# Adding the two halves of the light experts' gate and up products on ACT and DVE instead of PE

### What is the reference?

```python
def _swiglu(h, w_gate, w_up, w_down):
    return (jax.nn.silu(h @ w_gate) * (h @ w_up)) @ w_down

def _moe_swiglu(h, router_w, router_b, w_gate, w_up, w_down):
    t = h.reshape(B * S, D)                       # 256 x 1024
    logits = (t @ router_w).astype(jnp.float32) + router_b.astype(jnp.float32)
    top_logits, top_idx = lax.top_k(logits, TOP_K)            # 2 of 8
    gates = jax.nn.softmax(top_logits, axis=-1)
    combine = jnp.einsum('tk,tke->te', gates, jax.nn.one_hot(top_idx, N_EXPERTS, ...))
    y = jnp.zeros_like(t)
    for e in range(N_EXPERTS):                    # hidden width 3584 each
        y = y + combine[:, e:e + 1] * _swiglu(t, w_gate[e], w_up[e], w_down[e])
    return y.reshape(B, S, D)
```

### What does the change do?

ACT now copies only rows 64 to 127 of the gate product and of the up product, and writes them to rows 0 to 63 of GS and US. DVE adds rows 0 to 63 of PSUM to them in place. The silu and the product of silu and up read these sums in SBUF and cover 64 rows; rows 64 to 127 of ESIG and EH aren't written by light steps. The two matmuls per step against FOLD are gone, and the low half of the hidden values takes the transposed columns 0 to 63. The fold of a light expert's output (fold_y) stays on PE.

```diff
             def light_gate(step, done):
...
-                    act.wait_ge(foldg_done, step)
-                nc.scalar.activation(GS[:, :], PS[:, 0], ACT.Copy).then_inc(gs_copied, 1)
+                    act.wait_ge(egs_done, l_event(step - 1) + 1)
+                nc.scalar.activation(GS[0:HC, :], PS[HC:CAP, 0], ACT.Copy).then_inc(gs_copied, 1)
...
-                    act.wait_ge(foldu_done, step)
-                nc.scalar.activation(US[:, :], PS[:, 1], ACT.Copy).then_inc(us_copied, 1)
+                    act.wait_ge(eh_done, l_event(step - 1) + 1)
+                nc.scalar.activation(US[0:HC, :], PS[HC:CAP, 1], ACT.Copy).then_inc(us_copied, 1)
 
             def light_silu(step):
-                act.wait_ge(foldg_done, step + 1)
+                act.wait_ge(gsum_done, step + 1)
                 act.wait_ge(eh_done, l_event(step))
-                nc.scalar.activation(ESIG[:, :], PS[:, 0], ACT.Silu).then_inc(egs_done, 1)
+                nc.scalar.activation(ESIG[0:HC, :], GS[0:HC, :], ACT.Silu).then_inc(egs_done, 1)
...
+            def light_gate_sum(step):
+                dve.wait_ge(gs_copied, step + 1)
+                nc.vector.tensor_tensor(GS[0:HC, :], PS[0:HC, 0], GS[0:HC, :], ALU.add).then_inc(gsum_done, 1)
+
             def light_mult(step):
-                dve.wait_ge(foldu_done, step + 1)
+                dve.wait_ge(us_copied, step + 1)
+                link(nc.vector.tensor_tensor(US[0:HC, :], PS[0:HC, 1], US[0:HC, :], ALU.add))
                 dve.wait_ge(egs_done, l_event(step) + 1)
                 dve.wait_ge(et_done, l_event(step))
-                nc.vector.tensor_tensor(EH[:, :], PS[:, 1], ESIG[:, :], ALU.mult).then_inc(eh_done, 1)
+                nc.vector.tensor_tensor(EH[0:HC, :], US[0:HC, :], ESIG[0:HC, :], ALU.mult).then_inc(eh_done, 1)
...
-                lo_units(b + 10, 2)
+                lo_units(b + 10, 1)
+                light_gate_sum(ls)
+                lo_units(b + 11, 1)
...
-            def fold_gate(step):
-                pe.wait_ge(gs_copied, step + 1)
-                nc.tensor.matmul(PS[:, 0], FOLD[:, :], GS[:, :], start=True, stop=True).then_inc(foldg_done, 1)
-
-            def fold_up(step):
-                pe.wait_ge(us_copied, step + 1)
-                nc.tensor.matmul(PS[:, 1], FOLD[:, :], US[:, :], start=True, stop=True).then_inc(foldu_done, 1)
...
-                fold_gate(ls)
...
-                fold_up(ls)
```

More of the change, by code:

```diff
@@ L235, in hybrid_encoder @@
         gs_copied, us_copied = sem("gs_copied"), sem("us_copied")
-        foldg_done, foldu_done = sem("foldg_done"), sem("foldu_done")
+        gsum_done = sem("gsum_done")
         xgd_done, accd_done, xgs_in = sem("xgd_done"), sem("accd_done"), sem("xgs_in")
@@ L1484, in heavy_hidden_lo @@
                                         ALU.subtract).then_inc(etl_done, 1)
+            def light_gate_sum(step):
+                dve.wait_ge(gs_copied, step + 1)
+                nc.vector.tensor_tensor(GS[0:HC, :], PS[0:HC, 0], GS[0:HC, :], ALU.add).then_inc(gsum_done, 1)
             def light_mult(step):
-                dve.wait_ge(foldu_done, step + 1)
+                dve.wait_ge(us_copied, step + 1)
+                link(nc.vector.tensor_tensor(US[0:HC, :], PS[0:HC, 1], US[0:HC, :], ALU.add))
                 dve.wait_ge(egs_done, l_event(step) + 1)
                 dve.wait_ge(et_done, l_event(step))
-                nc.vector.tensor_tensor(EH[:, :], PS[:, 1], ESIG[:, :], ALU.mult).then_inc(eh_done, 1)
+                nc.vector.tensor_tensor(EH[0:HC, :], US[0:HC, :], ESIG[0:HC, :], ALU.mult).then_inc(eh_done, 1)
             def light_hidden_lo(step):
                 dve.wait_ge(eth_done, l_event(step) + 1)
-                nc.vector.tensor_tensor(EHTS[:, :, HC:CAP], PS[:, 4].rearrange("p (c s) -> p c s", s=CAP)[:, :, HC:CAP],
+                nc.vector.tensor_tensor(EHTS[:, :, HC:CAP], PS[:, 4].rearrange("p (c s) -> p c s", s=CAP)[:, :, 0:HC],
                                         EHTS[:, :, 0:HC].bitcast(f32), ALU.subtract).then_inc(etl_done, 1)
@@ L1549, in _ @@
             light_hidden_lo(ls - 1)
-            lo_units(END + 4, 4)
+            lo_units(END + 4, 2)
+            light_gate_sum(ls)
+            lo_units(END + 6, 2)
             light_mult(ls)
@@ L1553, in _ @@
             light_hidden_lo(ls)
-            lo_units(END + 10, 3)
+            lo_units(END + 10, 1)
+            light_gate_sum(ls + 1)
+            lo_units(END + 11, 2)
             light_mult(ls + 1)
@@ L2002, in light_in, with light_down @@
                 last.then_inc(used, 1)
-            def light_down(step, up_between=None):
+            def light_down(step):
                 n, p = light_of(step)
@@ L2010, in light_down @@
                 for h in range(2):
-                    if h == 1 and up_between is not None:
-                        fold_up(up_between)
                     wh, wl = next_unit(2)
@@ L2114, in _ @@
             light_in(4, 1)
-            fold_gate(ls + 1)
-            light_down(ls, ls + 1)
+            light_down(ls)
             hidden_t(l_event(ls + 1))
```

### What did one profiled run look like?

How to read it: one execution, slowest core, us unless ns; L and a number is a source line. 1 busy time by engine, 2 the same in 40 slices (tenths; PEclk the granted TensorE clock), 3 DMA queues, 4 the chain that set the end, 5 groups by cost and what they waited for, 6 DMA issues and landing times.

```text
span 1421.4 us, 15846 instructions
## 1 busy us (share of the span) xinstructions
PE 1364.3 (96%) x6116; PEld 1086.9 (76%) x6116; DVE 1123.2 (79%) x868; ACT 932.0 (66%) x775; POOL 55.6 (4%) x42
## 2 busy tenths in 40 slices
PE   8999988999999889999999999999999999999986
PEld 6888866888876778777777777777777777777764
DVE  5444566555457777999999999999899999899976
ACT  5444453444335456887787888787787887878773
POOL 0000001000000000010010010010010001000000
PEclk9999999999999979999999999999999999999999
DMA  9655405555545458999999999999999999999991
GB/s 370 267 180 179 175 30 188 207 181 190 175 164 203 178 220 311 405 407 418 397 399 421 394 407 414 408 401 410 396 406 419 409 395 409 407 403 413 412 377 77
DMA packets 65086, 448.58 MB, mean 316 GB/s; under 512 B 7585, under 2 KB 7729, under 8 KB 12656
## 3 DMA queue, kind: packets, MB, share of 16 engines
q1 hardware_dynamic: 60912, 434.20, 77.4%
q0 software_dynamic: 4096, 13.33, 3.1%
HBM read 441.74 MB, written 6.55 MB: 315 GB/s over the span
## 4 chain that ended last, share of the span: by engine, by line
PE 77%; DVE 18%; ACT 3%; issue 1%; DMA 1%; SPq 0%; ACTq 0%; DVEq 0%
PE PS L1579 19%; PE PS L1581 18%; PE PS L1580 18%; DVE LOE L1405 6%; PE PS L1999 5%; DVE LOD L1405 5%; PE PS L2000 5%; PE PS L2018 2%; PE PS L2019 2%; PE PS L2031 2%; PE PS L2035 1%; PE PS L1587 1%; PE PS L1908 1%; ACT HI L820 1%; DVE LOD L1049 1%
## 5 line engine op out<-in xcount | busy, mean ns | idle before, releaser
L820 ACT ACTIVATE HI<-RAW 128x2048 fp32r<-128x2048 f32 x248 | 462.6, 1917 | 6.2 <-PE PS L1581 6.2
L1405 DVE TENSOR_TENSOR LOD<-RAW,HI 128x2048 fp32r<-128x2048 f32 x124 | 280.4, 2287 | 18.4 <-ACT HI L820 18.3
L1049 DVE TENSOR_TENSOR LOD<-RAW,HI 128x2048 fp32r<-128x2048 f32 x71 | 162.6, 2291 | 159.5 <-ACT HI L622 159.4
L1405 DVE TENSOR_TENSOR LOE<-RAW,HI 128x2048 fp32r<-128x2048 f32 x124 | 279.0, 2285 | 7.2 <-ACT HI L820 7.2
L622 ACT ACTIVATE HI<-RAW 128x2048 fp32r<-128x2048 f32 x71 | 135.9, 1914 | 193.1 <-PE PS L1581 187.9
L1999 PE MATMUL PS<-HI,XES 128*128 128x512 f32 x448 | 184.0, 411 | 12.5 <-DVE LOE L1405 7.9
L1579 PE MATMUL PS<-HI,XEH 128*128 128x512 f32 x448 | 187.5, 418 | 0.0
L1581 PE MATMUL PS<-HI,XEL 128*128 128x512 f32 x448 | 175.2, 391 | 0.0
L820 ACT ACTIVATE HI<-EXTRA 128x2048 fp32r<-128x2048 f32 x82 | 157.3, 1918 | 0.0
L1579 PE MATMUL PS<-HI,XTH 128*128 128x512 f32 (+1 forms) x384 | 147.9, 385 | 3.9 <-DVE XTL L1060 3.9
L1581 PE MATMUL PS<-HI,XTL 128*128 128x512 f32 (+1 forms) x384 | 146.2, 381 | 0.0
(11 more groups left out here) (249 smaller groups left out, 2196.5 us busy)
## 6 DMA issues: line engine op xcount, KB each, us to landing
RAW<-in_we SPq DMA_DIRECT2D x254, 1024.0 KB, 7.8
EXTRA<-in_we SPq DMA_DIRECT2D x82, 1024.0 KB, 7.9
RAW<-in_w SPq DMA_DIRECT2D x71, 1024.0 KB, 4.9
RAW<-in_w SPq DMA_DIRECT2D x3, 512.0 KB, 8.4
acc_rows<-X POOLq DMA_DIRECT2D x3, 512.0 KB, 4.5
MTF<-in_memt SPq DMA_DIRECT2D x4, 256.0 KB, 6.9
XTF<-in_xt SPq DMA_DIRECT2D x1, 1024.0 KB, 14.1
X<-in_x SPq DMA_DIRECT2D x1, 1024.0 KB, 19.8
```

The costliest lines, as they stand in the source:

```text
L820: nc.scalar.activation(HI[:, split_slot(o)], raw_buf(n), ACT.Copy).then_inc(hi_done, 1)
L1049: nc.vector.tensor_tensor(LOD[:, u % RD], RAW[:, u % R], HI[:, u % RD].bitcast(f32), ALU.subtract).then_inc(lo_done, 1)
L1405: nc.vector.tensor_tensor(lo_slot(split_slot(o)), raw_buf(n), HI[:, split_slot(o)].bitcast(f32), ALU.subtract).then_inc(lo_done, 1)
```

### How fast was the old version?

| what | value |
|---|---|
| time, median of 3 | 1422.54 us |
| the profiled execution's own time | 1423.24 us |
| its span | 1421.4 us |
| PE busy | 1364.3 us, 96% |
| DVE busy | 1123.2 us, 79% |
| ACT busy | 932.0 us, 66% |
| ending chain by engine | PE 77%, DVE 18%, ACT 3% |
| DMA queue 1 | 434.20 MB, 77.4% of 16 engines' span |

### What did the forecast say?

With PE no longer the limit, DVE was taken to bound the kernel: 53 us idle less 37 added gives 16, less some 9 kept gives 7 us, so 1415.5 us, 8 times in 10 between 1407 and 1427.

### Did it help?

The kernel now needs 1.1% less time.

The changed kernel takes 1409.04 us (median of 4 runs, 1407.14 to 1409.92) where the kernel before takes 1422.91 us (median of 4, 1422.36 to 1424.46). The ratio is 0.9892, with a 95% interval from 0.9878 to 0.9905: the kernel became faster by 13.9 us, twice the 7 us that were forecast.

What follows compares the result with a forecast made beforehand.

Steps and rivals of the forecast that it cites:

- PE sets the pace: In the 28 weight-streaming steps PE was taken as the limit, busy 59.97 of 60 us in one stretch, 58.85 in another.
- 56 folds free 48 us: Two folds per step leave PE, each holding the chain of waits 0.86 us; 56 of them free 48 us of PE.
- DVE's idle time 53: DVE's idle time over 28 steps of 30 us, about 6.5%, near 53 us, which the change could at most use up.
- an added load of 37: Work landing on DVE: two more operations per step and a stop before the product, 1.3 us a step, 37 in all.
- 9 of idle time kept: Gathers and ACT's in-order copies of finished experts were to keep some 9 us of DVE's idle time.
- 1.30 us a step: DVE's addition per step: two 512-wide operations reading PSUM at 0.61 us each, plus an estimated 0.1 us stop.
- most of DVE's idle time hung on PE: DVE's idle time, such as 1.00 us before a low half, mostly hung on PE; with PE ahead most would go.
- the feared case: Strongest way to slower (slower: 0.25): DVE waits on ACT's order of work, three quarters stay, time rises 24 us.
- about 1432 us: Ceiling on the strongest way to slower, held there by the wait for the up half's fold that does go.
- the transfers are near their limit: The weights' transfers at 418 GB/s may be near their limit, which would cap the gain.
- a few us: Size to which the gain would be capped if the weights' transfers at 418 GB/s were near their limit.
- the light steps at the end gain nothing: The light steps at the end are bound by DVE and were to gain nothing.

### Why was the prediction right in direction and half the size?

The main cause: of the two folds per step only the up product's cost much time, because it stood in a loop through both engines that set the length of a round. With the up fold alone moved the kernel took 1407.49 us, against 1424.19 for the kernel before beside it, and had all of the gain; with the gate's fold alone moved it took 1420.94, against 1424.72. From DVE's product of the heavy step the loop runs through 12.3 us of DVE work, then through 17.9 us of PE work with the 0.86 us of the up fold, back to the next product: 30.47 us in a plain round (one without a gather, a finished expert or a slot map), as traced with the gate's fold alone moved. PE's own work in the kernel before is as long (busy 30.40 of a plain round's 30.43 us). The up fold is in both, so moving it shortens both; the gate's fold is only in the second. With both gone, DVE's own work of 29.87 us is the longest, and the time fell by 13.9 us.

Step by step:

- "PE sets the pace" was half of it. A matmul load of the folds' length that nobody waits for, put at both places, brought the time to 1429.33 us, so PE's time did count, and after the change PE was no longer full (58.27 us busy of 60 in one stretch). But the step "56 folds free 48 us" was mis-read: put back at the gate fold's place alone, the load cost 1.9 us. It went into a wait of 0.77 us for a low half from DVE. What the change took off the loop is 28 x 0.86 = 24 us. The Trainium skill, "Perfetto Trace Analysis", section "Identifying the Most-Contended Engine", says to optimize the most-contended engine first, the one of the highest occupancy, with TensorE's headroom judged by MFU or the busy share of its weight loads; in "Optimization Strategy" it says to look in that engine's gaps for what blocks it. The gate's fold moved alone shows why the second is needed: it took 0.86 us a round from an engine busy 59.97 of 60 us (its weight loads 47.12), for 3.8 us in all.
- The step that failed is the sum of the gain (DVE's idle time 53, less an added load of 37, less 9 of idle time kept, makes 7 us), and in it above all the load. Over 24 rounds DVE had 49.3 us of idle time before, its busy time rose by 24.2 us and 6.8 us stayed idle, which is the 18.3 us that these rounds lost. Scaled to 28 rounds, to compare, the three terms are 57.5, 28.2 and 8.0: the load was put 8.8 us too high, the idle time 4.5 too low and the part kept 1.0 too high, so all three made the gain too small. The ends, for which nothing was forecast, took back 4.1 us: 18.3 - 4.1 = 14.2 us between the two spans. Part of the idle term's miss is arithmetic: 6.5% of 28 x 30 us is 54.6, not 53. The idle time kept was given no working, so that it came out close is luck.
- The two additions themselves took the forecast 1.30 us a step (0.60 and 0.70). The load was smaller than that because idle gaps cost more than they show. An operation that follows another without a gap starts 0.07 to 0.09 us before its end (2.27 or 2.29 us long, 2.20 apart), and a gap loses that too. A plain round before was 1.83 us longer than DVE's 28.6 us of spacings, with 1.60 us of it shown as idle (28.83 busy of 30.43). Filling the gaps gave the difference back. Over the 24 rounds the gaps fell from 89 to 44, of which 24 are the new ones of 0.03 us ahead of the products; 69 fewer at 0.08 us each make 5.5 us, an estimate, of the 6.3 us by which the load and these 24 gaps (24.2 + 0.7) fell short of 24 x 1.30 = 31.2.
- That most of DVE's idle time hung on PE was right. DVE's waits for ACT's high halves, which had stood behind PE's transposes, fell over those 24 rounds from 29.7 us (25.0 + 4.7) to 4.6 (3.1 + 1.5), and the feared case, three quarters of the waits staying, didn't come. Its "about 1432 us" had no working: 24 us more are 1446.5, and no term led from there to 1432.
- That the transfers are near their limit was right, but the cap of "a few us" wasn't: they left room for the whole gain. With DVE's additions left out ACT waited for weights and took a unit every 2.48 us, 29.8 us per twelve, 0.6 us below the old round. A plain round of the changed kernel takes 29.87 us with DVE full and hardly a wait for weights (3.1 us in all). So three limits lie within 0.3 us: the transfers, DVE's own work, and the loop without the fold (30.47 - 0.86 = 29.6).
- That the light steps at the end gain nothing was right: from the 26th to the last light product it took 35.22 us before and 35.45 after. The half clock in the last down product (matmuls 0.43 us apart instead of 0.23) cost some 3 us in the traced runs. It isn't the change's own: it also shows with the gate's fold alone moved, and putting PE's load back in the last steps left it. What sets it stays open.

### What carries over to other kernels?

When two engines hand work back and forth, the period can be set by a loop through both and not by either one's sum. Follow the chain of waits from one instruction to the same one a round later, and ask of each piece of work whether it lies on that loop: of two equal folds here one was worth 17 us and the other 4. Then compute the next limits before counting the gain: here DVE's work and the transfers came within 0.7 us of the old round, so moving the second fold as well brought nothing.

### What did the runs show of the hardware?

The weights' stream held 423 GB/s (one unit of 1.0486 MB per 2.48 us) once ACT waited for it. The DMA share was 1.01 in plain rounds of every kernel, with or without such waits, so it didn't tell a limit from a queue that was merely kept full. What told was who waited: no wait of ACT for weights in the kernel before, 3.1 us in the changed one, 39.8 us with DVE's additions left out.

In the changed kernel DVE took 0.67 us for an addition on 64 partitions and 0.67 for a product on 128, both 512 wide with one input in PSUM. Half the partitions saved nothing; nor did it save anything to have both inputs in SBUF, with which the product on 64 partitions took 0.68 us.
